# The dilated stage's first four parts: the first tile's products inside the last expert head, the second tile's halves between the turned quarters, the rotation angles later

## The chip, the cores and the metric

The kernel runs on one core of a Trainium2 chip. Its engines work side by side, each through a queue of its own in order: TensorE (PE; matrix products and the transposes, which are products with an identity), VectorE (DVE), ScalarE (ACT) and GpSimd (POOL); SyncE (SP) issues most of the loads. They are held together by semaphores alone. The metric is the device time of one execution in microseconds (us). A difference under about 0.2% can't be told from none here.

## The reference, cut to what matters

What is computed is two model layers in float32 on 256 rows of 2048. The first ends with a retrieval of experts: 16 experts for each of 8 heads, whose rows are gathered, weighted and summed onto `x`. The second begins with the dilated mixer, whose first step is the wide product `x @ w_in`:

```python
def first_block(x, ...):
    ...
    h2 = rms_norm(x, ffn_norm_g[l])
    x = x + peer(h2, ...)            # sum over gathered rows of peer_up, weighted
    return x

def dilated_mixer(x, w_in, w_out, cos, sin):
    h = x @ w_in                     # 2048 x 20480
    ...
    for g, (window, dilation) in enumerate(DSA_PATTERNS):
        q = apply_rope(qkv[:, :, g, 0], cos, sin)
        k = apply_rope(qkv[:, :, g, 1], cos, sin)
        o, l = dilated_window_attention(q, k, qkv[:, :, g, 2], window, dilation)
```

`cos` and `sin` come from the positions, by `rope_tables`.

## The kernel before

The 256 rows of `x` are two tiles of 128 (`t` 0 and 1), held in `X`. A float32 product is made of three faster ones: both operands are split into a high and a low half, and `high x high`, `low x high` and `high x low` are added. The left operand, turned, lies in `XH` and `XL` (input_high and input_low in the trace); the halves of the weights are `w_hi` and `w_lo` (weights_high, weights_low).

The weights come in slabs of 512 columns; a slab is eight **parts** of 2 x 128 rows. A ring of four slots (`RING` = 4) holds the loaded parts, and `w_hi` and `w_lo` have four places each. For a part SyncE loads 512 KB (`fill`, once the low half of the part four before is made), ScalarE makes the high half (`hi_part`, L606, once the part four before is used: semaphore `parts_used`), VectorE or GpSimd the low half (`split_lo`, L618, semaphore `lo_made`), and TensorE multiplies: `product`, L675, twelve products a part, six for each tile, into the PSUM banks 0 and 1.

The last retrieval stage has 16 heads (head 0 to 15) of 16 gathered rows. TensorE adds a row to the sums in four other PSUM banks by a product with a diagonal of its weight (`sum_row`, L1875). In the last head the odd rows are added by VectorE instead (`add_row`, L1846). GpSimd issues the gathers (`load_row`, L1820), each after the row that held its place has been used. At the end VectorE adds the four banks to `X` (`add_sums`, L1855, semaphore `x2_ready` counts them).

The dilated stage then needs `x` turned, in four quarters for each tile: TensorE turns a quarter (`half_turn_pe`, transposes of L696), ScalarE takes the high half (`half_turn_act`, L1912), VectorE the low half (`half_turn_dve`, L1920, semaphore `turned`). The first tile is finished one pair of heads early, and its quarters are turned within head 14. The second tile's quarters come after the last head. Parts 0 to 3 of the dilated stage have both weight halves since head 6. Parts 4 to 7 lie loaded in the ring, but their halves can only be made when the places of 0 to 3 are used. Their low halves are VectorE's; from part 8 on they are GpSimd's, whose loop first waits for the eighth.

After the last head the queues held this:

- TensorE: quarters 0 and 1, parts 0 and 1, quarter 2, parts 2 and 3, quarter 3, then parts 4, 5 and on, each part both tiles. Part `u` waits for quarter `u // 2` of the second tile.
- ScalarE: the high halves of four quarters, the issue of the mask table (a load of 1024 KB, L2738), high half 4, the sines of the rotation (`rope_sines`, L1630 to L1633, with a table load), high halves 5, 6 and on.
- VectorE: the low halves of four quarters, the rotation angles (`rope_angles`, L1613 to L1624), low half 4, the rotation tables (`rope_tables`, L1639 to L1646, which need the sines), low halves 5, 6 and 7, then the wait for the masks and the stage's own work, first the rotation of slab 0 (L1601 to L1606), when part 7 is used.

The dilated stage has 320 parts, all in this order of hand-overs.

Of the kernel before, what the change touches and what calls it, by code (L numbers as in the profile page):

```python
# [18 lines left out]
NT = SEQ // P  # L19
D = 2048  # L20
KT = D // P
NC = 512
PK = 2
PARTS = KT // PK
RING = 4
# [76 lines left out]
def after(n, lead=0):  # L102

    return n + 1 + lead
# [248 lines left out]
def program(nc, I, out, table, stream, wide, narrow, early, matrices):  # L353
    ctx = ExitStack()
    with ctx:
# [297 lines left out]
                        in1=XH[:, 2 * u + k].bitcast(F32), op0=ALU.mult, op1=ALU.subtract)  # L653
                mv.then_inc(turned, 1)

        def product(pe, b, b_lead, w, w_lead, parts, need=None, width=NC, part_range=None, x0=0, turned_at=None):

            parts = list(parts)
            for j, u in enumerate(parts):
                if part_range and j not in part_range:  # L660
                    continue
                if j == 0 and b >= 2:
                    pe.wait_ge(evac[b % 2], 2 * (b // 2) + b_lead)
                if need is not None:
                    pe.wait_ge(lhs_lo, need + j + 1)
                if turned_at is not None:
                    pe.wait_ge(turned, after(turned_at + j))
                pe.wait_ge(lo_made, PARTS * w + u + 1 + PARTS * w_lead)
                for k in range(PK):
                    n = j * PK + k  # L670
                    hi, lo = w_hi[:, u % RING, k, 0:width], w_lo[:, u % RING, k, 0:width]
                    for t in range(NT):
                        at = slice(t * P, (t + 1) * P)
                        for m, (x, y) in enumerate(((XH, hi), (XL, hi), (XH, lo))):
                            mm = nc.tensor.matmul(PS[:, bank(b) + t, 0:width], x[:, x0 + n, at], y, start=n == 0 and m == 0,  # L675
                                                  stop=n == len(parts) * PK - 1 and m == 2)
                mm.then_inc(parts_used, 1)

        def made(eng, w, lead=0, part=PARTS - 1):

# [1242 lines left out]
        def half_turns(h, n, start):  # L1923

            q, odd = divmod(n - start, 2)
            return q if h == ROW_HEADS - 2 and 0 <= q < 4 and not odd else None

        def rows_pe(pe, h, n):

            q = half_turns(h, n, 3)  # L1930
            if q is not None:
                half_turn_pe(pe, 0, q)
            r, i = late_queries(h, n)
            if r is None:
                return
            x = X_PQ + 3 * r
            if i == 1:
                turn_keys(pe, r)
            if i % 2 and 3 <= i < 3 + 2 * PARTS:
                u = (i - 3) // 2  # L1940
                if u == 0:
                    pe.wait_ge(key_scores_in, 2 * r)
                query_part(pe, r, u)
            if i in (TOPK + 4, TOPK + 6):
                turn_queries(pe, r, (i - TOPK - 4) // 2)
            if i == TOPK + 9:
                score_keys(pe, r)
# [726 lines left out]
        @block.scalar  # L2674
        def _(act):

            act.dma_start(ident, table[:, 0:P]).then_inc(ident_in, 16)
            act.dma_start(early_in, early[:, 0:NVEC + PAIRS]).then_inc(early_loaded, 16)
            act.dma_start(tmp[:, 0:3].rearrange("p a n -> p (a n)"), early[:, NVEC + PAIRS:]).then_inc(vec_in, 16)
            act.dma_start(const[:, P:], table[:, P:N_CONST]).then_inc(const_in, 16)  # L2680
            act.dma_start(sinks[:, 1], I["attn_sink"].to_broadcast([P, HEADS])).then_inc(sink_in, 16)
            act.wait_ge(consts_set, 1)
            nc.scalar.activation(spare, eps_rms, ACT.Copy)
            act.wait_ge(early_loaded, 16)
            for q in range(4):
                for u in (2 * q, 2 * q + 1):
                    start_turn_hi(act, u)
                split_hi(act, W_U, 0, [q])
            for u in range(RING):
                split_hi(act, W_U, 0, [RING + u])  # L2690
                start_roots(act, u)
            for u in range(RING):
                split_hi(act, W_U + 1, 0, [u])
                start_sines(act, u)
            for n in range(-PARTS, SSM_SLOTS):
                w, u = ssm_part(n + RING)
                split_hi(act, w, 0, [u])
                ssm_act(act, n)
            finish_y(act, SSM_KT - 1)
            for a in range(A_OUT + PARTS // 2):  # L2700
                hi_part(act, PARTS * W_V + a + RING)
                a_act(act, a)

            act.dma_start(gain_all, I["ffn_norm_g"].to_broadcast([P, D])).then_inc(gain_in, 16)

            load_keys(act, 0)
            act.dma_start(pos_keep, I["positions_2"].rearrange("a (t p) -> p (a t)", p=P),
                          allow_slow_non_contiguous=True).then_inc(pos_in, 16)
            for a in range(A_OUT + PARTS // 2, A_END + PARTS):
                hi_part(act, PARTS * W_V + a + RING)  # L2710
                a_act(act, a)

            for r in range(2):
                if r:
                    take_keys(act, r)
                    split_hi(act, W_PQ + r + 1, 0, range(2, RING))
                take_query_rows(act, r)
                for u in range(2):
                    take_turn(act, X_PQ + 3 * r + 1 + u, 0, QK[:, 2 * u:2 * u + 2])
                load_keys(act, r + 1)  # L2720
                if r == 0:
                    split_hi(act, W_PQ + 1, 0, range(RING, RING + 2))
                    take_key_scores(act, 0)
                    split_hi(act, W_PQ + 1, 0, range(RING + 2, PARTS))
                    split_hi(act, W_PQ + 2, 0, range(2))
            for chosen in range(2):
                take_gates(act, chosen)
            for h in range(ROW_HEADS):
                gelu_head(act, h)
                for n in range(TOPK):  # L2730
                    if not by_dve(h, n):
                        spread_weight(act, h, n)
                    rows_act(act, h, n)

            for q in range(4):
                half_turn_act(act, 1, q)
            act.wait_ge(x2_ready, 4)
            act.dma_start(masks, table[:, N_CONST:]).then_inc(masks_in, 16)  # L2738
            for n in range(DSA_PARTS):
                hi_part(act, PARTS * W_DSA + n + RING)  # L2740
                if n == 0:
                    rope_sines(act)
                dsa_act(act, n)
                u = n - (DSA_PARTS - PARTS + 1)
                if u >= 0:
                    made(act, W_DO - 1, 0, u)
                    lhs_split_hi(act, YD, [u])
            for m in range(TAIL_SLOTS):
                if m < TAIL_PARTS:
                    hi_part(act, PARTS * W_DO + m + RING)  # L2750
                dsa_act(act, DSA_PARTS + m)
            act.wait_ge(o_read, 1 + H_D + HEADS)
            lhs_split_hi(act, YD, [KT // 2 - 1])
            for m in range(TAIL_PARTS, 4 * PARTS):
                hi_part(act, PARTS * W_DO + m + RING)
            ln_act(act, 0)
            turn_hi(act, X_MLA_IN)

            for n in range(len(M_ORDER)):
                mla_leave(act, n)  # L2760
                if n + RING < len(M_ORDER):
                    mla_hi(act, n + RING)
                mla_act(act, n)
            ln_act(act, 1)

        @block.vector
        def _(dve):
# [51 lines left out]
                        add_row(dve, h, n)  # L2819
                    rows_dve(dve, h, n)  # L2820
            add_sums(dve, ROW_HEADS // 2 - 1)
            for q in range(4):
                half_turn_dve(dve, 1, q)
            dve.wait_ge(pos_in, 16)
            nc.vector.tensor_copy(pos_i, pos_keep)

            rope_angles(dve)
            split_lo(dve, nc.vector, W_DSA, 0, [RING])
            rope_tables(dve)
            split_lo(dve, nc.vector, W_DSA, 0, range(RING + 1, PARTS))  # L2830
            dve.wait_ge(masks_in, 16)
            for n in range(DSA_PARTS + TAIL_SLOTS):
                dsa_dve(dve, n)
# [13 lines left out]
        def _(pe):  # L2847
# [29 lines left out]
                        sum_row(pe, h, n)  # L2877
                    rows_pe(pe, h, n)

            for n in range(DSA_PARTS):  # L2880
                slab, u = divmod(n, PARTS)
                if n in (0, 2, 4):
                    for q in {0: (0, 1), 2: (2,), 4: (3,)}[n]:
                        half_turn_pe(pe, 1, q)
                if slab == 0:
                    pe.wait_ge(turned, after(X_DSA_IN + 4 + u // 2))
                product(pe, B_DSA + slab, 0, W_DSA + slab, 0, range(PARTS), part_range=[u])
                dsa_pe(pe, n)
# [55 lines left out]
```

## Time and profile before

| | |
|---|---|
| runs | 3684.34, 3686.37, 3688.64 us; median 3686.37 |
| span of the profiled execution | 3686.1 us |
| busy: TensorE products | 3289.0 us (89%) |
| busy: VectorE, ScalarE, GpSimd | 1670.4, 1334.9, 2205.7 us |
| chain that ended last | TensorE 55%, DMA 24%, GpSimd 10% |

For the profiled execution the page gives the span, and no time of its own beside it. Its times run from the span's start. The chain is found from the last instruction backwards: at each step to what released it. A busy share is a mean over the whole span; the part that is looked at here lies between 2140 and 2215 us, where the last expert head ends and the dilated stage begins.

### The profile page before, as it was taken

What the parts mean: (1) busy time and instruction counts of PE and PEld (TensorE: products, weight loads), DVE (VectorE), ACT (ScalarE), POOL (GpSimd) and SP (SyncE); (2) the same over time, 40 slices, a digit from 0 to 9 for tenths busy, and PEclk for the clock granted to TensorE, in tenths of its full rate; (3) what the DMA queues carried; (4) which work ended last, traced back from release to release, by engine and by line L of the source; (5) the groups of instructions that cost most, each with busy time, mean ns of one, the idle gap of its engine ahead of it and who ended that gap; (6) DMA issues with size and microseconds to landing.
All of it is one profiled execution on the core that took longest, in us unless ns stands there. A gap on an engine that the chain in (4) does not pass through costs nothing.

```text
span 3686.1 us, 38752 instructions
## 1 busy us (share of the span) xinstructions
PE 3289.0 (89%) x13658; PEld 2324.8 (63%) x13658; DVE 1670.4 (45%) x2526; ACT 1334.9 (36%) x2017; POOL 2205.7 (60%) x1224
## 2 busy tenths in 40 slices
PE   8999999994787788777777789999999999989997
PEld 6888778883343243233232348888888888868886
DVE  7998154217665448445644542232223222321342
ACT  5777575452111011010100014444444444444553
POOL 3021767886444544454545438788778877866665
PEclk9999999997999999999999989999999999989998
DMA  7455544659999999999999965555545555544444
GB/s 217 135 149 142 163 141 160 222 172 351 419 419 420 422 419 421 421 421 419 421 417 422 421 238 177 169 174 174 170 170 174 175 170 168 169 161 140 135 137 148
DMA packets 231691, 936.75 MB, mean 254 GB/s; under 512 B 28000, under 2 KB 31072, under 8 KB 164960
## 3 DMA queue, kind: packets, MB, share of 16 engines
q0 software_dynamic: 76288, 538.74, 35.3%
q1 hardware_dynamic: 151776, 391.96, 32.8%
q10 hardware_dynamic: 3456, 3.75, 0.3%
q8 instruction: 110, 1.80, 0.2%
q14 instruction: 61, 0.50, 0.0%
HBM read 927.02 MB, written 2.10 MB: 252 GB/s over the span
## 4 chain that ended last, share of the span: by engine, by line
PE 55%; DMA 24%; POOL 10%; issue 5%; DVE 4%; ACT 1%; DVEq 1%; POOLq 0%; ACTq 0%; SPq 0%
PE products L675 32%; DMA arena<-peer_up_in,arena 20%; PE products L1343 9%; POOL weights_low L618 8%; PE products L1875 7%; DMA arena<-peer_down_in,arena 4%; POOL arena L1820 2%; DVE arena L1829 1%; PE products L1094 1%; PE products L2421 1%; PE products L2383 1%; PE products L1200 1%; PE products L1117 1%; PE products L1379 0%; PE products L1441 0%
## 5 line engine op out<-in xcount | busy, mean ns | idle before, releaser
L618 POOL TENSOR_TENSOR weights_low<-arena,weights_high 128x1024 fp32r<-128x1024 f32 x496 | 1218.8, 2465 | 407.6 <-ACT weights_high L606 406.6
L1875 PE MATMUL products<-arena 128*128 128x512 f32 x1984 | 941.1, 619 | 314.5 <-DMA arena<-peer_up_in,arena 233.0
L606 ACT ACTIVATE weights_high<-arena 128x1024 fp32r<-128x1024 f32 x612 | 646.5, 1059 | 1012.2 <-PE products L675 995.1
L675 PE MATMUL products<-weights_high,input_high 128*128 128x512 f32 x2432 | 992.6, 408 | 10.8 <-DVE weights_low L618 5.5
L675 PE MATMUL products<-weights_low,input_high 128*128 128x512 f32 x2432 | 954.2, 392 | 0.0
L675 PE MATMUL products<-weights_high,input_low 128*128 128x512 f32 x2432 | 952.5, 392 | 0.0
L1875 PEld LDWEIGHTS products<-arena 128*128 128x128 f32 x1984 | 370.5, 195 | 868.2 <-issue 451.2
L1829 DVE SCALAR_TENSOR_TENSOR arena<-arena 128x2048 f32<-128x2048 f32 x256 | 586.1, 2292 | 523.7 <-DMA arena<-peer_down_in,arena 523.1
L1820 POOL DMA_INDIRECT arena<-peer_up_in,arena x256 | 380.9, 1488 | 531.5 <-PE products L1875 507.5
L675 PEld LDWEIGHTS products<-weights_high,input_high 128*128 128x128 f32 x2432 | 459.7, 189 | 107.4 <-issue 14.8
L675 PEld LDWEIGHTS products<-weights_low,input_high 128*128 128x128 f32 x2432 | 458.6, 189 | 99.7
L675 PEld LDWEIGHTS products<-weights_high,input_low 128*128 128x128 f32 x2432 | 460.0, 189 | 93.6 <-issue 3.8
L1292 POOL TENSOR_TENSOR weights_low<-arena,weights_high 128x1024 fp32r<-128x1024 f32 (+1 forms) x113 | 263.3, 2332 | 145.8 <-ACT weights_high L1286 143.0
L1820 POOL DMA_INDIRECT arena<-peer_down_in,arena x256 | 276.3, 1079 | 114.2 <-issue 75.0
L1891 ACT ACTIVATE arena<-arena 128x128 f32<-128x128 f32 x248 | 91.7, 397 | 564.3 <-PE products L1875 544.8
L1286 ACT ACTIVATE weights_high<-arena 128x1024 fp32r<-128x1024 f32 (+1 forms) x109 | 112.0, 1028 | 184.4 <-PE products L1343 184.4
L1343 PE MATMUL products<-weights_high,arena_rounded 128*128 128x512 f32 (+1 forms) x512 | 154.9, 383 | 1.5 <-DVE arena_rounded L1577 1.5
L2129 POOL COPY arena<-arena 128x252 f32<-128x252 f32 x16 | 20.3, 1300 | 206.5 <-DVE arena L2223 206.5
L618 DVE TENSOR_TENSOR weights_low<-arena,weights_high 128x1024 fp32r<-128x1024 f32 x112 | 136.1, 1218 | 12.7 <-ACT weights_high L606 9.4
L1134 DVE TENSOR_TENSOR arena<-products,arena 128x128 f32<-128x128 f32 x96 | 29.9, 353 | 245.4 <-PE products L1094 245.4
L1601 DVE TENSOR_TENSOR arena<-products,arena 128x1024 f32<-128x1024 f32 (+3 forms) x41 | 34.4, 838 | 220.0 <-PE products L675 187.2
L1882 ACT ACTIVATE arena<-arena 128x16 f32<-128x16 f32 x16 | 3.5, 217 | 319.2 <-DVE arena L1834 319.2
(325 smaller groups left out, 2976.7 us busy)
## 6 DMA issues: line engine op xcount, KB each, us to landing
arena<-dsa_in SPq DMA_DIRECT2D x320, 512.0 KB, 3.5
arena<-w_in_in SPq DMA_DIRECT2D x128, 512.0 KB, 3.8
arena<-mla_wide_in SPq DMA_DIRECT2D x97, 512.0 KB, 3.5
arena<-w_attn_o_in SPq DMA_DIRECT2D x32, 512.0 KB, 4.2
arena<-w_out_in SPq DMA_DIRECT2D x32, 512.0 KB, 4.6
arena<-peer_w_query_in SPq DMA_DIRECT2D x32, 512.0 KB, 4.5
arena<-dsa_w_out_in SPq DMA_DIRECT2D x32, 512.0 KB, 3.7
arena<-glu_w_b_in SPq DMA_DIRECT2D x16, 512.0 KB, 3.5
```

The source lines that it names most:

```text
L606: nc.scalar.activation(w_hi[:, u % RING, :, at], ring[:, u % RING, :, at], ACT.Copy).then_inc(hi_made, 1)
L618: ops.tensor_tensor(w_lo[:, u % RING, :, at], ring[:, u % RING, :, at], w_hi[:, u % RING, :, at].bitcast(F32), op=ALU.subtract).then_inc(l ...
L675: mm = nc.tensor.matmul(PS[:, bank(b) + t, 0:width], x[:, x0 + n, at], y, start=n == 0 and m == 0, stop=n == len(parts) * PK - 1 and m == 2)
L1094: mm = nc.tensor.matmul(PS[:, D_SCORE_BANK, at:at + seen], QKD[:, buf, k, 0, t * P:(t + 1) * P], QKD[:, buf, k, 1, 0:seen], start=True, st ...
L1117: nc.tensor.matmul(PS[:, O_BANK, col:col + SEQ], VD[:, buf, g, 0], PTD[:, s % 2, 0:2 * P], start=g == 0, stop=False)
L1286: nc.scalar.activation(w_hif[:, n % RING, at], ringf[:, n % RING, at], ACT.Copy).then_inc(hi_made, 1)
L1292: nc.gpsimd.tensor_tensor(w_lof[:, n % RING, at], ringf[:, n % RING, at], w_hif[:, n % RING, at].bitcast(F32), op=ALU.subtract).then_inc(l ...
L1343: mm = nc.tensor.matmul(PS[:, 2 * side + t, 0:width], x[:, x0 + PK * u + k, q], y, start=u == 0 and k == 0 and m == 0, stop=last and k == ...
L1820: pool.indirect_dma_start(row_place(kind, h, n), None, I["peer_" + kind][0], bass.IndirectOffsetOnAxis(ap=experts[:, r, t, p, n:n + 1], ax ...
L1829: nc.vector.scalar_tensor_tensor(out=row, in0=row, scalar=1.0, in1=h2[:, t], op0=ALU.mult, op1=ALU.mult, accum_out=acts[:, h % 2, n:n + 1])\
L1875: mm = nc.tensor.matmul(PS[:, SUM_BANKS[q]], diag[:, d % ROWS], row[:, q * NC:(q + 1) * NC], start=h % 2 == 0 and n == 0, stop=bool(last))
L1891: nc.scalar.activation(diag[:, d % ROWS], ident, ACT.Copy, scale=weights[:, h % 2, n:n + 1]).then_inc(diag_ready, 1)
```

## The change

`product` takes a range of tiles, and counts a part as used when its second tile is done. TensorE makes the first tile's products of parts 0 and 1 after rows 6 and 10 of the last head, and those of parts 2 and 3 around the second tile's quarters 0 and 1; then the second tile's products of parts 0 to 3, with quarter 2 after part 1 and quarter 3 after part 3. On ScalarE the high halves of parts 4 and 5 go ahead of quarters 2 and 3, the mask table's issue behind quarter 3, and the sines behind high half 7. On VectorE the low halves of parts 4 and 5 go ahead of quarters 2 and 3, low half 6 ahead of the angles, low half 7 between the angles and the tables.

```diff
-        def product(pe, b, b_lead, w, w_lead, parts, need=None, width=NC, part_range=None, x0=0, turned_at=None):
+        def product(pe, b, b_lead, w, w_lead, parts, need=None, width=NC, part_range=None, x0=0, turned_at=None,
+                    tiles=range(NT)):
...
-                    for t in range(NT):
+                    for t in tiles:
...
-                mm.then_inc(parts_used, 1)
+                if NT - 1 in tiles:
+                    mm.then_inc(parts_used, 1)
...
+        def dsa_first(pe, u, t):
+
+            pe.wait_ge(turned, after(X_DSA_IN + 4 * t + u // 2))
+            product(pe, B_DSA, 0, W_DSA, 0, range(PARTS), part_range=[u], tiles=[t])
+
         def rows_pe(pe, h, n):
 
+            if h == ROW_HEADS - 1 and n in (6, 10):
+                dsa_first(pe, (n - 6) // 4, 0)
...
-            for q in range(4):
+            for q in range(2):
                 half_turn_act(act, 1, q)
-            act.wait_ge(x2_ready, 4)
-            act.dma_start(masks, table[:, N_CONST:]).then_inc(masks_in, 16)
             for n in range(DSA_PARTS):
                 hi_part(act, PARTS * W_DSA + n + RING)
-                if n == 0:
+                if n < 2:
+                    half_turn_act(act, 1, 2 + n)
+                if n == 1:
+                    act.wait_ge(x2_ready, 4)
+                    act.dma_start(masks, table[:, N_CONST:]).then_inc(masks_in, 16)
+                if n == 3:
                     rope_sines(act)
...
-            for q in range(4):
+            for q in range(2):
                 half_turn_dve(dve, 1, q)
+            for q in range(2):
+                split_lo(dve, nc.vector, W_DSA, 0, [RING + q])
+                half_turn_dve(dve, 1, 2 + q)
             dve.wait_ge(pos_in, 16)
             nc.vector.tensor_copy(pos_i, pos_keep)
-
+            split_lo(dve, nc.vector, W_DSA, 0, [RING + 2])
             rope_angles(dve)
-            split_lo(dve, nc.vector, W_DSA, 0, [RING])
+            split_lo(dve, nc.vector, W_DSA, 0, [RING + 3])
             rope_tables(dve)
-            split_lo(dve, nc.vector, W_DSA, 0, range(RING + 1, PARTS))
...
-            for n in range(DSA_PARTS):
+            for u in range(2, RING):
+                dsa_first(pe, u, 0)
+                half_turn_pe(pe, 1, u - 2)
+            for u in range(RING):
+                dsa_first(pe, u, 1)
+                if u % 2:
+                    half_turn_pe(pe, 1, 2 + u // 2)
+                dsa_pe(pe, u)
+            for n in range(RING, DSA_PARTS):
                 slab, u = divmod(n, PARTS)
-                if n in (0, 2, 4):
-                    for q in {0: (0, 1), 2: (2,), 4: (3,)}[n]:
-                        half_turn_pe(pe, 1, q)
```

TensorE's order from the last head on, before (L1875 are the rows, a row four products here, L696 the transposes, L675 the products of the dilated stage):

```order
L1875 MATMUL products<-arena 128x512 x56
L696 MATMUL products<-arena 128x128 x8
L675 MATMUL products<-weights_high,input_high 128x512
L675 MATMUL products<-weights_high,input_low 128x512
L675 MATMUL products<-weights_low,input_high 128x512
```

and the same place now (the lines are some two further on):

```order
L1877 MATMUL products<-arena 128x512 x40
L676 MATMUL products<-weights_high,input_high 128x512
L676 MATMUL products<-weights_high,input_low 128x512
L676 MATMUL products<-weights_low,input_high 128x512
L676 MATMUL products<-weights_high,input_high 128x512
L676 MATMUL products<-weights_high,input_low 128x512
L676 MATMUL products<-weights_low,input_high 128x512
L1877 MATMUL products<-arena 128x512 x8
```

Six products of the dilated stage stand between the last head's rows 6 and 8, and six more follow after rows 8 and 10.

VectorE's order after the last row, before (L1855 adds the sums, L1920 makes the quarters' low halves, L1613 to L1624 the angles, L618 a part's low half):

```order
L1855 TENSOR_TENSOR arena<-products,arena 128x512 x4
L1920 TENSOR_TENSOR input_low<-products,input_high 128x4x128 x4
L2825 COPY arena<-arena 128x2
L1613 CAST arena<-arena 128x2
L1617 TENSOR_SCALAR arena<-arena 128x96 x2
L1619 TENSOR_SCALAR arena<-arena 128x192
L1621 TENSOR_SCALAR arena<-arena 128x192
L1624 SCALAR_TENSOR_TENSOR arena<-arena 128x192 x3
L618 TENSOR_TENSOR weights_low<-arena,weights_high 128x1024
```

and now:

```order
L1857 TENSOR_TENSOR arena<-products,arena 128x512 x4
L1922 TENSOR_TENSOR input_low<-products,input_high 128x4x128 x2
L618 TENSOR_TENSOR weights_low<-arena,weights_high 128x1024
L1922 TENSOR_TENSOR input_low<-products,input_high 128x4x128
L618 TENSOR_TENSOR weights_low<-arena,weights_high 128x1024
L1922 TENSOR_TENSOR input_low<-products,input_high 128x4x128
L2840 COPY arena<-arena 128x2
L618 TENSOR_TENSOR weights_low<-arena,weights_high 128x1024
L1615 CAST arena<-arena 128x2
```

The low halves of parts 4, 5 and 6 have moved ahead of the angles, and the third and fourth quarter stand behind the low halves of parts 4 and 5.

ScalarE's order there, before (L1912 makes the quarters' high halves, L2738 issues the mask table, L606 makes a part's high half, L1630 to L1633 the sines):

```order
L1912 ACTIVATE input_high<-products 128x4x128 x4
L2738 DMA arena<-table_in 128x2048
L606 ACTIVATE weights_high<-arena 128x1024
L1630 ACT_TABLE_LOAD
L1630 ACTIVATE arena<-arena 128x192
L1631 ACTIVATE arena<-arena 128x192
L1633 ACTIVATE arena<-arena 128x192
L606 ACTIVATE weights_high<-arena 128x1024 x10
```

and now:

```order
L1914 ACTIVATE input_high<-products 128x4x128 x2
L606 ACTIVATE weights_high<-arena 128x1024
L1914 ACTIVATE input_high<-products 128x4x128
L606 ACTIVATE weights_high<-arena 128x1024
L1914 ACTIVATE input_high<-products 128x4x128
L2752 DMA arena<-table_in 128x2048
L606 ACTIVATE weights_high<-arena 128x1024 x2
L1632 ACT_TABLE_LOAD
L1632 ACTIVATE arena<-arena 128x192
L1633 ACTIVATE arena<-arena 128x192
L1635 ACTIVATE arena<-arena 128x192
L606 ACTIVATE weights_high<-arena 128x1024 x7
```

Four high halves stand ahead of the table load and the sines, where one stood.

## Rows read from the trace of the kernel before

**Rows 1.** The page's first line.

```profile
span 3686.1 us, 38752 instructions
```

**Rows 2.** Chain of waits in order of time: start us, us, what.

```profile
2164.71 2.35 DVE arena L1846
...
2167.16 2.48 DVE arena L1855 x4
...
2170.29 8.32 PE products L675 x24
2178.61 0.44 PE products L696 x4
2179.04 5.48 PE products L675 x24
...
2190.43 22.04 PE products L675 x84
```

**Rows 3.** TensorE's waits, 2190 to 3150 us: total us, times, longest.

```profile
PE products L675 <- DVE weights_low L618: 5.5, 1, 5.5
```

**Rows 4.** TensorE by stretches: length, busy us (instructions), granted clock, DMA share, GB/s.

```profile
2140.10:2146.00 5.90, 3.74 (x9) 1.00 1.01 422
...
2170.20:2175.50 5.30, 5.21 (x12) 0.50 0.00 0
...
2190.40:2196.10 5.70, 5.67 (x13) 0.50 0.50 174
```

**Rows 5.** TensorE's timeline: start us, us, instructions, idle time before and its releaser.

```profile
2141.40 3.71 PE L1875 MATMUL products<-arena 128*128 128x512 f32 x8 [1.27 <-DMA arena<-peer_up_in,arena]
...
2151.35 3.71 PE L1875 MATMUL products<-arena 128*128 128x512 f32 x8 [1.26 <-DMA arena<-peer_up_in,arena]
2157.29 8.84 PE L1875 MATMUL products<-arena 128*128 128x512 f32 x16 [2.24 <-DMA arena<-peer_up_in,arena]
2167.90 1.30 PE L696 MATMUL products<-arena 128*128 128x128 f32 x8 [1.77 <-DVE arena L1855]
...
2204.14 0.39 PE L675 MATMUL products<-weights_high,input_high 128*128 128x512 f32 x1
```

**Rows 6.** GpSimd's timeline: its last gather, and low halves of the dilated stage.

```profile
2147.35 0.94 POOL L1820 DMA_INDIRECT arena<-peer_up_in,arena  x1 [0.30 <-issue]
2197.13 2.40 POOL L618 TENSOR_TENSOR weights_low<-arena,weights_high 128x1024 fp32r<-128x1024 f32 x1 [48.84 <-ACT weights_high L606]
...
2208.26 3.06 POOL L618 TENSOR_TENSOR weights_low<-arena,weights_high 128x1024 fp32r<-128x1024 f32 x1 [0.29 <-ACT weights_high L606]
```

**Rows 7.** ScalarE's timeline after the last head.

```profile
2185.00 0.60 ACT L1912 ACTIVATE input_high<-products 128x512 fp32r<-128x512 f32 x1 [5.32 <-PE products L696]
...
2185.49 1.05 ACT L606 ACTIVATE weights_high<-arena 128x1024 fp32r<-128x1024 f32 x1
2186.56 1.28 ACT L1630 ACT_TABLE_LOAD   x1
2189.19 0.36 ACT L1630 ACTIVATE arena<-arena 128x192 f32<-128x192 f32 x1 [1.34 <-DVE arena L1624]
...
2189.87 0.46 ACT L1633 ACTIVATE arena<-arena 128x192 f32<-128x192 f32 x1
```

**Rows 8.** VectorE's timeline after the last head.

```profile
2185.63 0.69 DVE L1920 TENSOR_TENSOR input_low<-products,input_high 128x512 fp32r<-128x512 f32 x1 [5.23 <-ACT input_high L1912]
...
2186.47 0.17 DVE L1613 CAST arena<-arena 128x2 f32<-128x2 int32 x1
...
2189.07 1.22 DVE L618 TENSOR_TENSOR weights_low<-arena,weights_high 128x1024 fp32r<-128x1024 f32 x1
...
2206.86 2.19 DVE L1606 TENSOR_TENSOR arena<-arena 128x1024 f32<-128x1024 f32 x1
```

**Rows 9.** DMA issues, 2100 to 2260 us: size of each, median us to landing.

```profile
arena<-dsa_in SPq DMA_DIRECT2D x25, 512.0 KB, 3.4
arena<-table_in ACTq DMA_DIRECT2D x1, 1024.0 KB, 5.1
```

## The prediction

> **What bounds the kernel now.** I read the page first: the span is 3686.1 us [rows 1]. The median of the runs shown is 3686.37 us, so I make the sum against the span and add 0.3 us at the end. Then the chain of work that ended last, around the change [rows 2]: it goes through VectorE's last added row (2164.71 + 2.35), the four adds of the sums (2167.16 + 2.48), 24 products in 8.32 us from 2170.29, a turned quarter (0.44), 24 products in 5.48 us, a second turned quarter, and again products from 2190.43. The same work, 24 products, took 8.32 us in one place and 5.48 us in the other: 0.347 and 0.228 us each.
>
> The waits of TensorE from 2190 to 3150 us hold one line: 5.5 us for the low half of part 4 [rows 3]. For the rest of the dilated stage TensorE waits for nobody, so a microsecond taken from it at the start is taken from the span. The stretches explain the slow products [rows 4]: from 2170.2 to 2175.5 and from 2190.4 to 2196.1 the granted clock is 0.50, the lower level of 1.2 GHz, against 1.00, 2.4 GHz, beside the rows of the last head. Both slow stretches follow time in which TensorE hardly worked: between its last row's end (2157.29 + 8.84 = 2166.13) and 2170.29 only the eight transposes of 1.30 us [rows 5], and then the 5.5 us wait. Beside those rows it stood still for 1.27 us at a time.
>
> Fixed points are the last row of VectorE, done at 2167.06, and the first quarter of the second tile, ready at 2170.29. Part 8 begins at 2204.14 [rows 5]; all I have to find is when it begins now.
>
> **Products of the first tile, parts 0 and 1, inside the last head.** Six products after row 6 and six after row 10. Row 6 ends at 2141.40 + 3.71 = 2145.11, row 10 at 2151.35 + 3.71 = 2155.06 [rows 5]. At the higher clock six cost 6 x 0.228 = 1.37 us, at the lower 2.6. The next row's data came 1.27 us later in the first place and 2.24 us later in the second, so a following row starts 0.1 us late at most, 1.3 at the lower clock. Their cover is the gathers: TensorE's row gives its place back before the products are issued, and the last gather was issued at 2147.35, after row 7, which VectorE adds [rows 6]. No gather waits for rows 8 and later. The last row then still starts with its data and ends at 2166.1, ahead of VectorE's 2167.06. Operands are there: the first tile was turned a head earlier. Cost 0; if the clock were low in both places, the last row could end at about 2168, one microsecond lost.
>
> **The hole after the last row.** Parts 2 and 3 of the first tile (12 products, 2.7 us) go around the first two turned quarters. From about 2166.0: six products to 2167.4, a wait for the first add (the quarter could begin at 2167.90 [rows 5], and still does), the transposes, six products to 2169.7, the second quarter, to 2170.1. The first quarter's low half is at TensorE at 2170.29 as before, the second's some 1.4 us later than before, and only part 2 wants that. Cost 0.
>
> **From 2170.29 on.** There remain 24 products of the second tile (5.48), two quarters (0.88) and parts 4 to 7 (48 products, 10.96): 17.3 us, so part 8 could begin at 2187.6, against 2204.14: **16.5 us less**. In terms: 24 products moved ahead, 5.48; two slow stretches, 8.32 - 5.48 = 2.84 and 22.04 - 84 x 0.2283 = 2.87; the wait, 5.5; together 16.7, the same but for ends that overlap. For this the other engines must keep up, and the clock must not fall.
>
> **Who is next late.** I follow the two queues, with 0.60 us for a high quarter, 1.05 for a high half and 1.28 for the table load on ScalarE [rows 7], 0.69 for a low quarter and 1.22 for a low half on VectorE, and 2.6 us for the angles (from 2186.47 until the low half behind them begins at 2189.07) [rows 8]. ScalarE's high half of part 4 waits for part 0 to be used whole (2171.8): ready 2172.9. VectorE's low half 2174.2; behind it in VectorE's queue the third quarter, 2175.0; low half 5 at 2176.6; the fourth quarter 2178.0; low half 6 at 2179.9; the angles to 2182.7; low half 7 at 2183.9. TensorE wants part 4 at 2176.5, 5 at 2179.3, 6 at 2182.0, 7 at 2184.8. So slacks of 1.5 to 2.7, and 0.9 us at part 7. The angles, once on TensorE's path, now lie beside parts 5 and 6; the table load lies on ScalarE ahead of them.
>
> ScalarE waits for the angles with the high half of part 8 queued behind: sines from 2182.7 to 2183.8 (2189.19 to 2190.33 before), high half 8 at 2184.9, GpSimd's low half 2.40 us later [rows 6], at 2187.4. TensorE wants it at 2187.6. **That is the tight place**: 0.2 us of slack where there were 4.6 (2197.13 + 2.40 = 2199.53 against 2204.14). Then GpSimd makes a part in 2.40 and TensorE uses one in 2.74, so it gains 0.3 us per part.
>
> Against it stands VectorE's rotation of slab 0, which comes just then. The add in the arena at 2206.86 took 2.19 us where a subtraction of the same 1024 columns with both inputs in SBUF took 1.22 [rows 8], and GpSimd's low half beside it 3.06 instead of 2.40 [rows 6]. So GpSimd loses 0.66 us there, at most VectorE's whole 1.2, now at part 10 where slack would be about 0.9. The Trainium skill, SBUF — State Buffer, section SBUF: two separate sides, says that VectorE with two SBUF inputs and GpSimd take turns at one pair of ports, the later one blocked for a whole instruction; the rows agree, with 2.19 for 1.22 and 3.06 for 2.40. By that rule GpSimd loses at most one such instruction of VectorE there, 1.2 us, 0.3 more than the slack, and the gain would be 16.2 us, as without it.
>
> The bounds of the tight place: nothing, if every hand-over is as in the rows, and 3.5 us if each of the four from the angles to the low half is 0.6 late and GpSimd loses 1.2. I take 0.3, near the lower end, since the durations have rows.
>
> The transfers: the slot of part 8 comes free when low half 4 is made (2174.2), and lands in 3.4 us [rows 9]; wanted at 2183.8. The masks are issued by ScalarE some 8 us earlier, at 2177.4, and land in 5.1 us; wanted by VectorE only for the masked scores of the stage, and its queue reaches the wait after low half 7 and the tables. Cost 0.
>
> Sum: 16.5 - 0.3 = 16.2 us; 3686.1 - 16.2 + 0.3 = **3670.2 us**.
>
> **Rivals.** First, the clock falls once more between 2166 and 2176, since TensorE still waits there for the adds and the first low quarter. One slow stretch costs 2.84 us: 3673.0. For it: the clock fell after 2166 before. Against: the gaps left are about 0.5 and 0.3 us, while gaps of 1.27 left it at 1.00. The Trainium skill, TensorE: Matmul & The Clock Gate, section What's actually happening, says that the low clock is the default and activity releases it; no run here shows yet where these gaps fall. Chance 12%.
>
> Second, the chain from the angles through ScalarE to GpSimd is later than I have it: TensorE waits 1 to 3.5 us in all at parts 7 to 10, and if the wait is long the clock falls too. 3671.5 to 3676.5, middle 3673.7. For it: 0.2 us of slack. Chance 19%.
>
> Third, the change doesn't do what it says: the high half of part 4 now stands behind TensorE's own progress, and the quarters behind the low halves, so that the 5.5 us wait and its slow stretch remain. Then only 5.48 + 2.84 = 8.3 us are won: 3678.1. Against: 1.5 us of slack. Chance 4%.
>
> Fourth, slower: GpSimd becomes the bound. Having lost its lead of 4.6 us it could stay behind, with each low half held up by VectorE as the one of 3.06 us was. 312 of the stage's 320 parts follow. It decides from 2.74 us per part on TensorE's side; 16.2/312 = 0.05 more, 2.79 us a part, eats the whole gain, and with 3.06 at every part the time would be 312 x 0.32 = 100 us above my sum, 3770. Against: VectorE's work of that kind comes once or twice a slab of eight parts, and the others at 2.40 leave GpSimd 0.3 us each to come back. Chance 3%.
>
> **How the numbers follow.** The forecast, 3670.2 within some 2 us, has 62%. A range of 3667 to 3676.5 takes it in with the spread of the runs shown (some 2 us either way), the first rival and the second to its far end; the third and fourth stay outside. A measurement can tell 0.2%, 7.4 us, so faster means below 3679.0. All but the fourth and part of the third lie there: faster 92%, within 4%, slower 4%.
>
> **What would show it.** In the new profile part 8 begins near 2187.6; the granted clock is near 1.00 from 2166 to 2187; TensorE waits neither for a low half of VectorE nor, by more than 0.5 us, for one of GpSimd; the last row ends at 2166.1. Wrong would be a 0.50 stretch after 2166, waits at parts 7 to 10, a later last add, or waits of TensorE on GpSimd spread over the stage.

## The result, and the profile after

| | median of 21 runs each | range |
|---|---|---|
| before | 3684.83 us | 3679.48 to 3688.72 |
| changed | 3678.72 us | 3676.84 to 3681.63 |

The ratio is 0.9985, 95% interval 0.9979 to 0.9991: 6.1 us faster, where 16.2 were forecast and the range ended at 3676.5. This is 0.17%, less than the 0.2% named at the start; with 21 runs each, the interval lies wholly below 1. The span of the profiled execution is 3675.9 us, against [rows 1].

Everything up to part 8 went as worked out. TensorE's timeline around part 8 (start us, us, instruction), and TensorE by stretches (length, busy, granted clock, DMA share, GB/s), both of the changed kernel:

```profile
2186.25 0.39 PE L676 MATMUL products<-weights_low,input_high 128*128 128x512 f32 x1
2186.47 0.39 PE L676 MATMUL products<-weights_high,input_high 128*128 128x512 f32 x1
```

```profile
2166.20:2184.00 17.80, 17.39 (x84) 1.00 0.42 152
2201.20:2205.20 4.00, 3.98 (x12) 0.50 0.40 131
2205.20:2225.00 19.80, 19.80 (x90) 1.00 0.40 132
```

Part 8 begins at 2186.47, 20.60 us after VectorE's first add of the sums (2165.87, below). In the kernel before it was 2204.14 - 2167.16 = 36.98 us [rows 2, 5]: 16.4 us won, 16.5 forecast. Up to part 8 the granted clock stays at 1.00, where it was 0.50 twice [rows 4]. But there is a slow stretch again at 2201.2, and TensorE's waits from 2120 to 3150 us tell what lies ahead of it:

```profile
PE products L1202 <- DVE arena L1608: 6.4, 1, 6.4
PE products L1877 <- DMA arena<-peer_up_in,arena: 6.2, 6, 1.3
PE products L1877 <- ACT arena L1893: 2.3, 1, 2.3
PE products L698 <- DVE arena L1857: 0.5, 1, 0.5
```

The 5.5 us of [rows 3] are gone. In their place stand 6.4 us at L1202, the first transposes of slab 0's rotated rows, which wait for VectorE's rotation (L1603 to L1608). VectorE's timeline of the changed kernel shows why the rotation was late:

```profile
2165.87 2.48 DVE L1857 TENSOR_TENSOR arena<-products,arena 128x512 f32<-128x512 f32 x4
...
2181.25 1.22 DVE L618 TENSOR_TENSOR weights_low<-arena,weights_high 128x1024 fp32r<-128x1024 f32 x1
2182.54 0.36 DVE L1641 TENSOR_TENSOR arena<-arena 128x192 f32<-128x192 f32 x1
...
2183.53 0.22 DVE L1646 TENSOR_SCALAR arena<-arena 128x128 f32<-128x128 f32 x1
2183.66 2.44 DVE L1648 TENSOR_SCALAR arena<-arena 128x128 f32<-128x128 f32 x1
2186.02 2.42 DVE L1646 TENSOR_SCALAR arena<-arena 128x64 f32<-128x64 f32 x1
2188.35 2.46 DVE L1648 TENSOR_SCALAR arena<-arena 128x64 f32<-128x64 f32 x1
2190.73 2.45 DVE L1646 TENSOR_SCALAR arena<-arena 128x64 f32<-128x64 f32 x1
2193.10 2.43 DVE L1648 TENSOR_SCALAR arena<-arena 128x64 f32<-128x64 f32 x1
2195.74 1.22 DVE L1603 TENSOR_TENSOR arena<-products,arena 128x1024 f32<-128x1024 f32 x1 [0.21 <-issue]
2196.88 0.68 DVE L1604 TENSOR_TENSOR arena<-products,arena 128x512 f32<-128x512 f32 x1
...
2198.25 2.91 DVE L1608 TENSOR_TENSOR arena<-arena 128x1024 f32<-128x1024 f32 x1
```

and GpSimd's timeline beside it:

```profile
2183.54 16.54 POOL L618 TENSOR_TENSOR weights_low<-arena,weights_high 128x1024 fp32r<-128x1024 f32 x7 [36.53 <-ACT weights_high L606]
```

The rotation tables end with eight small operations. The third still takes 0.22 us. GpSimd begins its first low half at 2183.54, and from then on each takes 2.4 us, the length of a low half (16.54 / 7 = 2.36): the last five fill 2183.66 to 2195.53. No idle time stands before them; the waiting is inside their busy time. L1603 and L1604, which read PSUM and one operand in SBUF, run at 1.22 and 0.68 us beside the same low halves. In the kernel before, the tables end ahead of GpSimd's first low half (2197.13 [rows 6]), and the same operations are short there, as two rows of its VectorE show:

```profile
2191.48 0.22 DVE L1646 TENSOR_SCALAR arena<-arena 128x128 f32<-128x128 f32 x1
...
2191.92 0.19 DVE L1646 TENSOR_SCALAR arena<-arena 128x64 f32<-128x64 f32 x1
```

The chain that ended last, in order of time, gives the loss:

```profile
2193.18 2.35 DVE arena L1648
...
2198.25 2.92 DVE arena L1608
2201.18 0.04 issue
2201.22 1.12 PE products L1202 x4
2202.34 4.22 PE products L676 x12
2206.56 0.44 PE products L1202 x4
2206.99 19.08 PE products L676 x84
```

6.4 us of waiting, and at the lower clock 12 products in 4.22 instead of 2.77 us and four transposes in 1.12 instead of 0.44: 8.5 us given back of 16.4.

### The profile page after: what moved, and what is told of

It is laid out like the page before. It is cut to its first block, busy times and chain, and to the rows that moved or that the text cites. A ratio compares the mean times of both kernels' runs of the same rounds, so it can differ in the third digit from the quotient of the medians.

```text
span 3675.9 us, 38756 instructions
## 1 busy us (share of the span) xinstructions
PE 3282.0 (89%) x13658; PEld 2319.9 (63%) x13658; DVE 1680.8 (46%) x2526; ACT 1334.9 (36%) x2017; POOL 2202.6 (60%) x1224
## 4 chain that ended last, share of the span: by engine, by line
PE 54%; DMA 24%; POOL 10%; issue 5%; DVE 5%; ACT 1%; DVEq 1%; POOLq 0%; ACTq 0%; SPq 0%
PE products L676 31%; DMA arena<-peer_up_in,arena 20%; PE products L1345 8%; POOL weights_low L618 8%; PE products L1877 7%; DMA arena<-peer_down_in,arena 4%; POOL arena L1822 2%; DVE arena L1831 1%; PE products L1096 1%; PE products L2430 1%; PE products L2392 1%; PE products L1202 1%; PE products L1119 1%; PE products L1381 0%; PE products L1443 0%
## 5 line engine op out<-in xcount | busy, mean ns | idle before, releaser
L618 POOL TENSOR_TENSOR weights_low<-arena,weights_high 128x1024 fp32r<-128x1024 f32 x496 | 1217.1, 2461 | 401.0 <-ACT weights_high L606 400.3
L606 ACT ACTIVATE weights_high<-arena 128x1024 fp32r<-128x1024 f32 x612 | 646.4, 1059 | 1008.5 <-PE products L676 986.5
L618 DVE TENSOR_TENSOR weights_low<-arena,weights_high 128x1024 fp32r<-128x1024 f32 x112 | 136.3, 1218 | 14.4 <-ACT weights_high L606 11.2
L1603 DVE TENSOR_TENSOR arena<-products,arena 128x1024 f32<-128x1024 f32 (+3 forms) x41 | 34.4, 838 | 209.7 <-PE products L676 177.3
```

Source lines behind the costliest of these rows:

```text
L606: nc.scalar.activation(w_hi[:, u % RING, :, at], ring[:, u % RING, :, at], ACT.Copy).then_inc(hi_made, 1)
L618: ops.tensor_tensor(w_lo[:, u % RING, :, at], ring[:, u % RING, :, at], w_hi[:, u % RING, :, at].bitcast(F32), op=ALU.subtract).then_inc(l ...
```

## The experiments

The theory (blocked ops): VectorE's small operations of the tables, from SBUF to SBUF, are each held up for a whole low half of GpSimd, and that makes the rotation late. The main rival (lost lead): the tables are late because they stand behind the angles and the sines now, with or without GpSimd.

For comparing traces of different kernels I use one length, from VectorE's first add of the sums to the transposes behind the second run of 84 products (in the changed kernel 2226.07 - 2165.87 = 60.20 us). It leaves out the last head with its gathers, and with it the products that were moved into it; they did not make that head longer, since row 10 begins 9.99 us after row 6 there (2150.12 - 2140.13), 9.95 before [rows 5]. For the profiled execution of before the length is 68.04 us.

**GpSimd held back.** The changed kernel, and GpSimd's loop waits for the tables:

```diff
+        tables_made = sem("tables_made")
...
             rope_tables(dve)
+            nc.vector.memset(spare, 0.0).then_inc(tables_made, 1)
...
             pool.wait_ge(lo_made, PARTS * (W_DSA + 1))
+            pool.wait_ge(tables_made, 1)
```

> The changed kernel, with one wait added: GpSimd's loop over the low halves of parts 8 and on starts only when VectorE has written the rotation tables. Theory (blocked ops): in the changed kernel five small operations of the tables took 2.4 us each instead of 0.2, each behind a whole low half of GpSimd; with GpSimd held they take 0.2 again, the tables end about 11 us earlier, TensorE's 6.4 us wait for the rotation of slab 0 and the 2.4 us of low clock behind it go, and a wait of about 0.5 us for low half 8 comes in. Time against the kernel before: 14 to 15 us shorter (the changed kernel: 6.1 shorter). Rival (lost lead): the tables are late because they stand behind the sines and the angles, whatever GpSimd does; then the wait stays and holding GpSimd back can only cost: 3 to 6 us shorter than before.

Measured: 3671.80 against 3684.70 us, ratio 0.9960 (0.9946 to 0.9973), 12.9 us shorter; length 52.80. VectorE's timeline there, and what TensorE waited for besides rows of the last head:

```profile
2183.09 0.22 DVE L1649 TENSOR_SCALAR arena<-arena 128x128 f32<-128x128 f32 x1
2183.22 0.19 DVE L1647 TENSOR_SCALAR arena<-arena 128x64 f32<-128x64 f32 x1
...
2183.53 0.19 DVE L1649 TENSOR_SCALAR arena<-arena 128x64 f32<-128x64 f32 x1
```

```profile
PE products L677 <- POOL weights_low L619: 0.7, 1, 0.7
PE products L699 <- DVE arena L1858: 0.6, 1, 0.6
```

The same operations, at the same place behind the sines, take 0.2 us each. The wait for the rotation is gone; the forecast wait for low half 8 is there, 0.7 for 0.5 us. By the two gains, 12.9 and 6.1 us, a kernel that starts GpSimd later is 6.8 us faster than the changed one. The rival, 3 to 6 us shorter, has fallen. The 14 to 15 us of the theory were not quite reached, which the table below comes back to.

**Low half 7 last.** The same effect without a new semaphore, since GpSimd's loop waits for low half 7:

```diff
-            split_lo(dve, nc.vector, W_DSA, 0, [RING + 3])
             rope_tables(dve)
+            split_lo(dve, nc.vector, W_DSA, 0, [RING + 3])
```

> The changed kernel, with one step moved: VectorE makes low half 7 after the rotation tables instead of before them. GpSimd's loop waits for low half 7, so it cannot start before the tables are written. Theory (blocked ops): the tables take 1.8 us again, the wait for the rotation goes, and TensorE waits about 2 us for low half 7 instead (too short a wait for a slow stretch): 12 to 13 us shorter than before. Rival (lost lead): tables at the same place behind the sines, the wait stays: 4 to 6 us shorter.

Measured: 3673.50 us, 11.2 shorter, ratio 0.9968 (0.9956 to 0.9981); length 55.39. TensorE's wait there:

```profile
PE products L676 <- DVE weights_low L618: 1.8, 1, 1.8
```

The tables take 0.19 to 0.23 us an operation, and the wait for the rotation is gone. I had expected no slow stretch behind so short a wait, but one came: the granted clock is 0.72 from 2186.1 to 2188 and 0.50 from there to 2190, and the chain has 48 products in 12.79 us where 48 x 0.228 = 10.96 would do at the higher clock. So low half 7 costs 1.8 us twice, the 3.7 us between this length and that of the tables inside the last head (51.67, below).

**Two more small operations.**

```diff
                     V.tensor_scalar(sin[:, :, n * half:(n + 1) * half], T[0][:, :, lo:lo + half], 4.0 * n - 2.0, None,
                                     ALU.mult)
+            for n in range(2):
+                V.tensor_scalar(T[3 + n][:, :, 0:32], T[0][:, :, HD // 2:HD // 2 + 32], 4.0 * n - 2.0, None,
+                                ALU.mult)
             dve.drain()
```

> The changed kernel, with two more small operations (128 x 64, results not used) behind the eight of the rotation tables. Theory (blocked ops): each waits for a whole low half of GpSimd, 2.4 us, and TensorE waits 4.8 us longer for the rotation: 1 to 2 us shorter than before, 4.8 us longer than the changed kernel. Rival (lost lead, the operations cost their own 0.2 us): 0.4 us longer than the changed kernel, 5 to 6 us shorter than before.

Measured: 3681.39 us, 3.3 shorter than before, ratio 0.9990 (0.9981 to 0.9999); length 62.78. VectorE's timeline and TensorE's wait:

```profile
2195.66 4.67 DVE L1651 TENSOR_SCALAR arena<-arena 128x64 f32<-128x64 f32 x2
...
2203.05 1.23 DVE L1608 TENSOR_TENSOR arena<-arena 128x1024 f32<-128x1024 f32 x1
```

```profile
PE products L1202 <- DVE arena L1608: 9.3, 1, 9.3
```

The two cost 4.67 us on VectorE, 2.3 each, as the theory has it and twelve times the 0.19 of that form. The time is 2.8 us longer than the changed kernel's by the two gains, between the 4.8 of the theory and the 0.4 of the rival, so the rows decide. TensorE's wait is 2.9 us longer instead of 4.8: by 2203 GpSimd had used up the parts it could make while TensorE stood still, and the add in the arena (L1608), 2.91 in the changed kernel, met no low half and took 1.23. My sum had left that out.

**Tables inside the last head.** Angles after VectorE's row 9, sines on ScalarE after its last weight, tables after row 13:

```diff
+            rope_sines(act)
...
-                if n == 3:
-                    rope_sines(act)
...
+                    if h == ROW_HEADS - 1 and n == 9:
+                        dve.wait_ge(pos_in, 16)
+                        nc.vector.tensor_copy(pos_i, pos_keep)
+                        rope_angles(dve)
+                    if h == ROW_HEADS - 1 and n == 13:
+                        rope_tables(dve)
...
-            dve.wait_ge(pos_in, 16)
-            nc.vector.tensor_copy(pos_i, pos_keep)
             split_lo(dve, nc.vector, W_DSA, 0, [RING + 2])
-            rope_angles(dve)
             split_lo(dve, nc.vector, W_DSA, 0, [RING + 3])
-            rope_tables(dve)
```

> The changed kernel, with the rotation angles made by VectorE after row 9 of the last head, the sines by ScalarE after its last weight, and the tables by VectorE after row 13, all in time in which these engines wait for gathered rows; after the head VectorE makes low halves 4 to 7 with nothing between them. Theory (blocked ops): the tables meet no low half of GpSimd; the wait for the rotation and its slow clock go, and so does the tight place at part 8: 15 to 17 us shorter than before, the whole of the sum worked out from the trace of before. Rival (lost lead): the same, since the tables are early here too. A second rival (the gain ahead of part 8 is smaller than the traces say, since the profiled execution of before was a slow one): under 12 us shorter.

Measured: 3670.86 against 3684.70 us, ratio 0.9957 (0.9943 to 0.9970), 13.8 us shorter; length 51.67. The chain of work that ended last runs on TensorE without a gap there:

```profile
2176.77 0.43 PE products L698 x4
2177.20 19.09 PE products L676 x84
2196.30 0.44 PE products L1202 x4
```

This is the whole sum: 68.04 - 51.67 = 16.4 us between the two traces. Between the medians it is 13.8, less than the 15 to 17 forecast. This version beats the kernel before and the changed one.

**Halves alone.** The kernel before with only ScalarE's and VectorE's new order:

> The kernel before with the orders of ScalarE and VectorE alone changed (low halves 4 to 6 ahead of the angles, quarters 2 and 3 behind them, tables last); TensorE's products stand as before. Ahead of part 8 the 5.5 us wait and one slow stretch of 2.8 us go: part 8 begins 8.3 us earlier. Theory (blocked ops): the tables end just as GpSimd's loop starts, five or so small operations are held for 2.4 us each, and TensorE waits some 7 us for the rotation of slab 0 with 2.4 us of low clock behind it: the gain is given back, the time is that of before within 3 us. Rival (the loss belongs to the earlier products, not to the order on VectorE): 8 us shorter.

Its edit is the part of the change's diff in these two engines. Measured: 3684.62 against 3683.46 us, ratio 1.0001 (0.9992 to 1.0010); length 67.57. VectorE's timeline, GpSimd's and one of TensorE's waits:

```profile
2193.84 0.22 DVE L1644 TENSOR_SCALAR arena<-arena 128x128 f32<-128x128 f32 x1
2193.98 2.44 DVE L1646 TENSOR_SCALAR arena<-arena 128x128 f32<-128x128 f32 x1
...
2203.41 2.43 DVE L1646 TENSOR_SCALAR arena<-arena 128x64 f32<-128x64 f32 x1
```

```profile
2193.85 16.55 POOL L618 TENSOR_TENSOR weights_low<-arena,weights_high 128x1024 fp32r<-128x1024 f32 x7 [43.44 <-ACT weights_high L606]
```

```profile
PE products L1200 <- DVE arena L1606: 6.4, 1, 6.4
```

The 5.5 us wait is gone, and the same new wait of 6.4 us takes its place. The loss comes with the new orders of VectorE and ScalarE and needs nothing of the new products; its place is again the tables, from GpSimd's first low half on.

**Products alone.** The kernel before with only TensorE's new products:

> The kernel before with TensorE's products alone changed (first tile's products in the last head and around the quarters); ScalarE and VectorE keep their order of before. Theory: 24 products (5.48 us) and one slow stretch (2.84) are won ahead of part 4; the wait for low half 4 stays, about 5.5 to 6 us, with its slow stretch; the tables stand ahead of low halves 5 to 7 and so meet no low half of GpSimd. 6 to 8 us shorter than before, as much as or more than the whole change gave. Rival (the products inside the head delay its end or the gain is not there): under 4 us.

Measured: 3677.69 against 3683.46 us, 5.8 shorter, ratio 0.9983 (0.9974 to 0.9992); length 60.13. TensorE's wait:

```profile
PE products L676 <- DVE weights_low L618: 5.5, 1, 5.5
```

So half of the change gives as much as the whole of it, 5.8 and 6.1 us. Part 8 begins 29.08 us after the first add here (2194.38 - 2165.30) and 20.60 in the changed kernel: the other half won 8.5 us ahead of part 8 and lost as much behind it.

**Before once more.** One more execution of the unchanged kernel, since its runs spread over 9 us:

> The kernel before, unchanged, in another execution. Its runs spread from 3680 to 3688 us, the profiled one lies near the upper end. If the spread arises around the change, the two slow stretches after 2166 us or the 5.5 us wait differ here; if not, this stretch takes the same 37 us from VectorE's last row to part 8, and the difference lies in other stages.

Measured: 3685.46 us; length 66.54. Its chain of work that ended last:

```profile
2166.06 2.48 DVE arena L1855 x4
...
2169.19 7.31 PE products L675 x24
...
2176.94 5.49 PE products L675 x24
...
2188.34 21.52 PE products L675 x84
```

Against the same numbers of products at the higher clock (24 in 5.49 us, 84 in 19.09) the two slow stretches cost 1.82 and 2.43 us here; in the execution shown first it was 2.84 and 2.95 [rows 2]. The wait is 5.5 us in both. With 66.54 in place of 68.04 the lengths give these gains, beside the medians:

| kernel | length, us | 66.54 less it | gain of medians |
|---|---|---|---|
| changed | 60.20 | 6.3 | 6.1 |
| GpSimd held back | 52.80 | 13.7 | 12.9 |
| tables inside the head | 51.67 | 14.9 | 13.8 |
| low half 7 last | 55.39 | 11.2 | 11.2 |
| two more operations | 62.78 | 3.8 | 3.3 |
| halves alone | 67.57 | -1.0 | -1.2 |
| products alone | 60.13 | 6.4 | 5.8 |

All agree within 1.1 us, so no larger effect outside this stretch is seen. The forecasts of four gains were too high even at their lower ends, 14, 15, 12 and 6 us against 12.9, 13.8, 11.2 and 5.8; the longer slow stretches of the execution shown first make up to 1.5 us of such a miss, and low half 7 last has a slow stretch of its own. The spans of the two executions of before differ by 2.7 us, of which these 1.5 lie in the stretch and 1.1 ahead of it (first add at 2167.16 and 2166.06). Why the runs spread was not followed further.

## Why the prediction was wrong

- **Products inside the head, cost 0: right.** Row 10 kept its distance from row 6, as said above; the last two gathers were issued at 2144.11 and 2146.07, the first of them 0.27 us behind TensorE's row 6 as before, and TensorE's last row ended 1.1 us before VectorE's (2164.68 and 2165.78).
- **The hole and the clock: right.** The clock stayed at 1.00 between 2166 and 2184; the first rival did not come.
- **Part 8 16.5 us earlier: right in the traces,** 16.4.
- **The tight place at part 8:** 0.3 us were put aside, and none was needed. GpSimd's low half 8 began at 2183.54, and TensorE did not wait at part 8. The second, third and fourth rivals did not come either; that the third's time, 3678.1, lies near the measured one is chance, since its 5.5 us wait is gone.
- **The step that failed** is a term put at nothing: the tables behind low half 7 and the rotation behind them, which TensorE's first transposes of slab 0 (L1202) wait for. The prediction has VectorE's queue pass on "after low half 7 and the tables. Cost 0", and no wait for the rotation in the sum. I had followed the tables' start and never their end. Low half 7 sets GpSimd's loop free, so the tables run beside it by the new order. I had read the collision in the trace, 2.19 for 1.22 and 3.06 for 2.40, had cited the Trainium skill, SBUF — State Buffer, section SBUF: two separate sides, for it, and had priced it for one operation, the add of the rotation, and for GpSimd. The one who lost was VectorE: five times 2.2 us, 11.2 in all, of which 6.4 reached TensorE as a wait, with 2.1 of low clock behind it, 8.5 us together. That section of the Trainium skill says that the later one is blocked for the whole instruction, and the five rows agree. I applied it to an instruction with two SBUF inputs and not to the small ones with one, though it counts some of these too, those in a two-port mode; that the five run in such a mode is inferred from their being held, and no run shows it by itself.
- **A second, smaller error is the base.** I took the profiled execution and the three runs shown for typical ones. The median of 21 runs lay 1.6 us below the base of the sum (3684.8 against 3686.4). The two slow stretches cost 5.79 us in the profiled execution, in another 4.25; this makes 1.5 of the 2.6 us between the full gain of 16.4 us in the traces and the 13.8 between medians, and the rest stays open. The lower base and the smaller gain would have nearly cancelled in the time, by luck: 3684.7 - 13.8 = 3670.9 with the tables inside the head, where 3670.2 was forecast.

## What to carry to other kernels

When a step moves on VectorE, ask what GpSimd does during every one of its operations until the last, and not only when it starts: here five short `tensor_scalar` operations from SBUF to SBUF, beside a GpSimd engine without pauses, cost one GpSimd instruction each, and 1 us in all became 12. What sets GpSimd free (here low half 7) belongs behind such a run if TensorE can spare it, or the run belongs where GpSimd is idle, which gave the most here. A busy row eleven times as long as its twin (2.44 and 0.22 us) was a wait that the list of waits did not show.

## What the runs showed of the hardware that I had not expected

The five small operations lost every round: between two low halves exactly one of them got through (starts at 2183.66, 2186.02, 2188.35, 2190.73, 2193.10, 2.3 to 2.4 us apart), and GpSimd was not slowed by them, 2.36 us a low half. Operations of VectorE that read PSUM kept their time beside GpSimd: L1603 took 1.22 us there and 1.23 with GpSimd idle, in the run with two more operations. Nor was every short operation from SBUF to SBUF held: in the kernel before, a reciprocal of 128x2 (L1148) took 0.17 us at 2329.16, inside a low half that began at 2327.70, and 0.17 at 2260.64 with GpSimd idle. And the same program meets the low clock for different lengths: 2.84 and 2.95 us of loss in one execution, 1.82 and 2.43 in another, with the same waits ahead of them within 0.1 us (1.8 or 1.9 and 1.1 us ahead of the first, 5.5 ahead of the second); and in the run with low half 7 last one followed a wait of 1.8 us.
